# The opening GLU's first half on scale-only rows, with the adaLN shift added as a bias afterwards

**Profiler page.** One profiled execution on the slowest core, in us unless ns is written; L12 is line 12 of the kernel. 1 busy time (PEld: TensorE's weight loads), 2 busy tenths in 40 slices (PEclk: granted clock), 3 DMA queues, 4 the chain that ended last, 5 costly groups with the idle time before them and its releaser, 6 DMA issues.

```text
span 1188.4 us, 19065 instructions; the slowest of 8 cores (1185.0 to 1188.4 us)
## 1 busy us (share of the span) xinstructions
PE 1115.2 (94%) x6512; PEld 580.6 (49%) x6512; DVE 674.2 (57%) x1131; ACT 426.9 (36%) x754; POOL 162.6 (14%) x141
## 2 busy tenths in 40 slices
PE   1399999999999999999999999999999989999994
PEld 1265776444445677644444444444444434444441
DVE  6243766946653266588788767776045832210567
ACT  3231335834442233583466644556000034420000
POOL 4000011112100000111321021210150000003300
PEclk9999999999999999999999999999999989999998
DMA  9999776998646753398764694637955499554412
GB/s 214 151 170 174 112 104 88 178 183 160 72 72 92 109 88 46 50 176 156 125 121 97 125 155 108 124 72 172 183 78 99 94 209 169 84 83 72 71 54 88
DMA packets 151782, 141.93 MB, mean 119 GB/s; under 512 B 37860, under 2 KB 140516, under 8 KB 151432
## 3 DMA queue, kind: packets, MB, share of 16 engines
q0 software_dynamic: 104144, 86.65, 52.8%
q1 hardware_dynamic: 47544, 54.07, 16.6%
HBM read 202.04 MB, written 16.78 MB: 184 GB/s over the span
## 4 chain that ended last, share of the span: by engine, by line
PE 77%; DVE 11%; issue 5%; DMA 5%; ACT 1%; DVEq 0%; POOL 0%; another core or an unknown queue 0%; ACTq 0%; SPq 0%; POOLq 0%
PE bank L161 77%; DMA wada<-w_ada 4%; DVE slot L484 2%; DVE x1r L499 2%; DVE x1r L1122 1%; DVE gt L1120 1%; DMA y<-x1r 1%; DVE wo L1247 1%; DVE fT L1102 1%; PE bank L515 1%; DVE x L499 1%; DVE x L501 1%; DVE x L648 0%; DVEq L72 0%; ACT slot L489 0%
## 5 line engine op out<-in xcount | busy, mean ns | idle before, releaser
L161 PE MATMUL bank<-hT,wb 128*128 128x512 bf16 (+4 forms) x2304 | 414.7, 333 | 6.5 <-DVE hT L743 3.3
L161 PEld LDWEIGHTS bank<-hT,wb 128*128 128x128 bf16 x2304 | 222.2, 97 | 174.5 <-issue 15.2
L161 PE MATMUL bank<-h2T,wb 128*128 128x512 bf16 x1024 | 226.4, 381 | 6.6 <-ACT rr L1100 4.9
L161 PE MATMUL bank<-wb,fT 128*128 128x512 bf16 x1024 | 221.3, 379 | 1.0 <-ACT rr L1100 1.0
L161 PEld LDWEIGHTS bank<-h2T,wb 128*128 128x128 bf16 x1024 | 100.1, 98 | 127.7 <-issue 10.8
L161 PEld LDWEIGHTS bank<-wb,fT 128*128 128x128 bf16 x1024 | 100.2, 98 | 122.0 <-issue 1.5
L1102 DVE TENSOR_TENSOR fT<-rr 128x512 bf16<-128x512 bf16 x128 | 63.9, 514 | 98.9 <-ACT rr L1100 98.8
L1100 ACT ACTIVATE rr<-bank,pvec 128x512 bf16<-128x512 f32 x128 | 84.2, 683 | 97.4 <-PE bank L161 86.0
L489 ACT ACTIVATE slot<-slot,eps 128x1 f32<-128x1 f32 (+1 forms) x65 | 17.9, 291 | 275.4 <-DVE slot L486 257.4
L802 ACT ACTIVATE sg<-bank,pvec 128x396 f32<-128x396 f32 (+3 forms) x96 | 51.8, 541 | 93.1 <-PE bank L161 81.2
L1120 DVE TENSOR_TENSOR gt<-bank,g2b 128x512 f32<-128x512 f32 x32 | 21.7, 680 | 107.8 <-PE bank L161 107.8
(11 more groups left out here) (102 smaller groups left out, 1051.0 us busy)
## 6 DMA issues: line engine op xcount, KB each, us to landing
wb<-w_in POOLq DMA_DIRECT2D x18, 1024.0 KB, 14.4
wb<-w_up POOLq DMA_DIRECT2D x16, 1024.0 KB, 12.0
wb<-w_down POOLq DMA_DIRECT2D x16, 1024.0 KB, 9.8
wada<-w_ada POOLq DMA_DIRECT2D x12, 1024.0 KB, 21.2
wb<-w_in POOLq DMA_DIRECT2D x20, 512.0 KB, 11.3
xt<-xs SPq DMA_DIRECT2D x16, 512.0 KB, 12.4
x<-xs SPq DMA_DIRECT2D x16, 512.0 KB, 5.7
x1d<-x SPq DMA_DIRECT2D x16, 512.0 KB, 3.7
```

The lines of the kernel that those rows point to most:

```text
L161: inst = pe.h.matmul(out, lhsT, rhs, start=self.first, stop=last)
```

**Timings so far.**

| What | Before |
|---|---|
| Median time | 1190.25 us (1190.23 to 1190.26) |
| Profiled execution | 1189.46 us, span 1188.4 us (slowest core) |
| TensorE matmul busy | 1115.2 us, 94% of the span |
| VectorE busy; ScalarE busy | 674.2 us; 426.9 us |
| Chain that ended last, by engine | TensorE 77%, VectorE 11%, DMA 5% |
| Of it, from the start of the span | DMA of `wada`: 45.27 us from 4.70 us |
| Of it, the GLU | TensorE: 56.52 us from 63.71 us, to 120.23 us |
| `wada` transfers, issue to landing | median 21.2 us, at most 81.1 us |
| DMA from 0 to 100 us | mean 176 GB/s |

**Reference program.**

```python
mod = silu(c) @ w_ada + b_ada                 # (1, 6D), D = 1024
shift1, scale1, gate1, shift2, scale2, gate2 = split(mod, 6)
h = layernorm(x) * (1 + scale1) + shift1      # no learned parameters in this layernorm
z = h @ w_in + b_in                           # a_val | a_gate | b_gb | b_gc | b_x | g_a | g_b, 1024 columns each
u = a_val * sigmoid(a_gate)                   # the opening GLU
y_a = silu(layernorm(causal_conv31(u) + bias)) @ w_a_out + b_a_out
y_b = (b_gb * causal_conv3(b_gc * b_x)) @ w_b_out
merged = sigmoid(g_a) * y_a + sigmoid(g_b) * y_b
x = layernorm(alpha * x + (1 + gate1) * (merged @ w_o + b_o))
h = layernorm(x) * (1 + scale2) + shift2
out = layernorm(alpha * x + (1 + gate2) * (relu(h @ w_up + b_up)**2 @ w_down + b_down))
```

**Change tried.** The shift is taken out of the first half of block 0's GLU: `scale` writes the rows times (1 + scale1) into a second buffer `hs`, and `half` makes the two raw products from it and copies them as f32 out of PSUM. When the shift is there, its product with the same weights (64 matmuls of one column) is added to the input bias; `finish` applies bias, sigmoid and product to the raw sums during the second half of the GLU, which runs on `hT`, modulated as before. The order of transfers on the GpSimd queue becomes: scale1's `wada`, the first half's weights, shift1's `wada`, the second half's weights; the rows are loaded in three portions, the second and third once weights have landed. gate1's columns are loaded late in the GLU and used in the next stage; the later `wada` tiles follow at other steps.

```diff
@@ -376,7 +376,7 @@
     for b in range(NB):
         for g in range(2):
             for c_ in (1024 + g * 512, g * 512):
-                if b == 0 and g == 0:
+                if b == 0:
                     wtiles.append([(0, 256, wsrc2(w_in, c_)), (256, 512, wsrc2(w_in, c_ + 256))])
                 else:
                     wfull(w_in, 0, c_)
@@ -413,13 +413,14 @@
...
-    def ws_first():
+    def ws_first(mid):
         for i in range(NWB):
             ws["slot"][i] = ws["free"].pop(0)
         for i, x_ in ((0, 0), (1, 0), (0, 1), (1, 1)):
             ws_issue(i, (x_,))
-        for i in range(2, NWB):
-            ws_issue(i, (0, 1))
+        mid()
+        for i, x_ in ((2, 0), (3, 0), (2, 1), (3, 1)):
+            ws_issue(i, (x_,))
         ws["issued"] = NWB
 
     def ws_get():
@@ -476,6 +477,10 @@
...
+    shb = sb(OFF_TQ + 2432, [128, 8], BF16, "shb")
+    bfin = sb(OFF_TQ + 2464, [128, 8], F32, "bfin")
+    r_shb, r_bfin = newres("shb", OFF_TQ + 2432, 32), newres("bfin", OFF_TQ + 2464, 32)
 
 
...
@@ -691,45 +696,67 @@
 
 
     sp.dma(pvec, pvec_d, own("pvec"), writes=[r_pvec])
-    P1 = p1_setup(0, x_ring(0, [OFF_TMP + 12288] + [OFF_P + i * 4096 for i in range(4)] + [OFF_UR + i * 4096 for i in range(4)]),
+    P1 = p1_setup(0, x_ring(0, [OFF_TMP + 12288] + [OFF_H[1] + i * 4096 for i in range(4)] + [OFF_UR + i * 4096 for i in range(4)]),
                   [OFF_WT + i * 2048 for i in range(5)], True, 3)
...
-    for nt in (2, 3, 0, 1):
+    for nt in (2, 3):
         ada_load(nt, OFF_CB + nt * 8192, nt)
-    ws_first()
-    for nt in (4, 5):
-        ada_load(nt, OFF_H[1] + (nt % 2) * 8192, "h%d" % (nt % 2))
+    ws_first(lambda: [ada_load(nt, OFF_CB + nt * 8192, nt) for nt in (0, 1)])
     cst_f = sb(OFF_TMP + 1024, [128, 256], F32, "cstf")
     r_cstf = newres("cstf", OFF_TMP + 1024, 1024)
-    for i in range(9):
+    for i in range(4):
         P1["load"](i)
     for i in range(4):
         sp.dma(arow[i], rows_d[0:1, i * 512:(i + 1) * 512], own("arow%d" % i), writes=[r_arow[i]])
     sp.dma(cst_f, cst_d, own("cst"), writes=[r_cstf])
+    sp.wait_ev(wb_res[0][0].w)
+    for i in range(4, 7):
+        P1["load"](i)
+    sp.wait_ev(wb_res[1][0].w)
+    for i in range(7, 9):
+        P1["load"](i)
...
-    for i in range(11):
-        if i < 9:
-            P1["stats"](i)
-            P1["root"](i)
-        if 1 <= i < 10:
-            P1["norm"](i - 1)
-        if i >= 2:
-            P1["trans"](i - 2)
+    def ln0_tiles(lo_, hi_):
+        for i in range(lo_, hi_ + 2):
+            if i < hi_:
+                P1["stats"](i)
+                P1["root"](i)
+            if lo_ + 1 <= i <= hi_:
+                P1["norm"](i - 1)
+            if i >= lo_ + 2:
+                P1["trans"](i - 2)
+
+    ln0_tiles(0, 4)
     dve.op(lambda e: e.tensor_copy(cactb, cact.unsqueeze(2).broadcast_to([128, 8, 128])), reads=[r_cact], writes=[r_cactb])
     dve.op(lambda e: e.tensor_copy(cmask, cst_f), reads=[r_cstf], writes=[r_cmask])
     bi_ = brot.next()
-    ada_cols((2, 3, 0, 1), bi_)
+    ada_cols((2, 3), bi_)
     ada_mod(bi_, 0, SC1, True, r_mod1)
-    ada_mod(bi_, 8, SH1, False, r_mod1)
+
+    hs = sb(OFF_P, [128, KC, TW], BF16, "hs")
+    _g = new_group(fw, ["hs%d%s" % (c, x_) for c in range(3) for x_ in "ab"], OFF_P, OFF_P + HSZ)
+    r_hs = [(_g[2 * c], _g[2 * c + 1]) for c in range(3)]
+
+    def scale(c):
+        hT, rh = P1["hT"], P1["r_hT"]
+        r0_, r1_ = CH[c]
+        for kc in range(KC):
+            x_ = 0 if kc < 5 else 1
+            src_, dst_ = hT[:, kc, r0_ * PW:r1_ * PW], hs[:, kc, r0_ * PW:r1_ * PW]
+            rd = [rh[1 + t][x_] for t in range(r0_, r1_)] + [rh[0][x_], r_mod1]
+            if kc < 5:
+                dve.op(lambda e: e.tensor_scalar(dst_, src_, modT[:, SC1 + kc:SC1 + kc + 1], None, ALU.mult), reads=rd, writes=[r_hs[c][x_]])
+            else:
+                act.op(lambda e: e.activation(dst_, src_, AF.Identity, scale=modT[:, SC1 + kc:SC1 + kc + 1]), reads=rd, writes=[r_hs[c][x_]])
 
...
-    modulate(0)
+
+    RAW = [OFF_CB + 16384 + i * 3200 for i in range(5)] + [OFF_H[1] + i * 3200 for i in range(5)] + [OFF_TMP + 6144, OFF_TMP + 9344]
+    raw = {}
+
+    def half(j, c, wg, rg, wv, rv):
+        c0, n = CH[c][0] * PW, (CH[c][1] - CH[c][0]) * PW
+        off = RAW[len(raw)]
+        t_ = [sb(off + i * 1600, [128, 400], F32, "raw") for i in range(2)]
+        r_ = [newres("raw%d_%d" % (len(raw), i), off + i * 1600, 1600) for i in range(2)]
+        for i, (w_, rw) in enumerate(((wg, rg), (wv, rv))):
+            bi = brot.next()
+            grp = PEGroup(pe, bank_res[bi])
+            for kc in range(KC):
+                grp.mm(bank_ap[bi][:, 0:n], w_[:, kc, j * 128:(j + 1) * 128], hs[:, kc, c0:c0 + n], [rw[j // 2]] + list(r_hs[c]), last=(kc == KC - 1))
+            if i == 0:
+                act.op(lambda e: e.activation(t_[i][:, 0:n], bank_ap[bi][:, 0:n], AF.Identity), reads=[bank_res[bi]], writes=[r_[i]])
+            else:
+                dve.op(lambda e: e.tensor_copy(t_[i][:, 0:n], bank_ap[bi][:, 0:n]), reads=[bank_res[bi]], writes=[r_[i]])
+        raw[(j, c)] = (t_, r_)
+
+    def first_glu():
+        wg, rg, ig = ws_get()
+        wv, rv, iv = ws_get()
+        scale(0)
+        w4 = (wg, rg, wv, rv)
+        half(0, 0, *w4)
+        half(1, 0, *w4)
+        ln0_tiles(4, 7)
+        scale(1)
+        half(0, 1, *w4)
+        half(1, 1, *w4)
+        half(2, 0, *w4)
+        half(3, 0, *w4)
+        ln0_tiles(7, 9)
+        scale(2)
+        half(2, 1, *w4)
+        half(3, 1, *w4)
+        for j in range(4):
+            half(j, 2, *w4)
+        bi = brot.next()
+        ada_cols((0, 1), bi)
+        ada_mod(bi, 0, SH1, False, r_mod1)
+        dve.op(lambda e: e.tensor_copy(shb, modT[:, SH1:SH1 + 8]), reads=[r_mod1], writes=[r_shb])
+        bi = brot.next()
+        for i, (w_, rw) in enumerate(((wg, rg), (wv, rv))):
+            for j in range(4):
+                grp = PEGroup(pe, bank_res[bi])
+                for kc in range(KC):
+                    grp.mm(bank_ap[bi][:, 4 * i + j:4 * i + j + 1], w_[:, kc, j * 128:(j + 1) * 128], shb[:, kc:kc + 1], rw + [r_shb], last=(kc == KC - 1))
+        ws_release(ig)
+        ws_release(iv)
+        modulate(0)
+        for i, col in ((0, PV_BIN + 8), (1, PV_BIN)):
+            dve.op(lambda e: e.tensor_tensor(bfin[:, 4 * i:4 * i + 4], bank_ap[bi][:, 4 * i:4 * i + 4], pvec[:, col:col + 4], ALU.add),
+                   reads=[bank_res[bi], r_pvec], writes=[r_bfin])
 
 
     def token_mix(b, p1, off_p, off_mg, glu_side, xc_side, gb_side, merge_side, after_gb):
@@ -763,8 +844,7 @@
 
         u = sb(OFF_U, [128, KC, TW], BF16, "u")
         r_u = [[newres("u%d_%d" % (j, c), OFF_U + (j * TW + CH[c][0] * PW) * 2, (CH[c][1] - CH[c][0]) * PW * 2) for c in range(3)] for j in range(8)]
-        ur = sb(OFF_UR, [128, 4, 8, 2, PW], BF16, "ur")
-        r_ur = [new_group(fw, ["ur%d_%d" % (jb, c) for c in range(3)], OFF_UR + jb * 16 * PW * 2, OFF_UR + (jb + 1) * 16 * PW * 2) for jb in range(4)]
+        ur, r_ur = None, None
...
+        def relay(j, c):
+            jb = j // 2
+            dma_group(sp, [(ur[GC * r:GC * (r + 1), jb], u[:, 2 * jb:2 * jb + 2, r * PW:(r + 1) * PW]) for r in range(*CH[c])],
+                      own("ur%d_%d" % (jb, c)), reads=[r_u[2 * jb][c], r_u[2 * jb + 1][c]], writes=[r_ur[jb][c]])
+
+        def finish(j, c):
+            t_, r_ = raw.pop((j, c))
+            c0, n = CH[c][0] * PW, (CH[c][1] - CH[c][0]) * PW
+            act.op(lambda e: e.activation(t_[0][:, 0:n], t_[0][:, 0:n], AF.Sigmoid, bias=bfin[:, j:j + 1], scale=1.0),
+                   reads=[r_[0], r_bfin], writes=[r_[0]])
+            dve.op(lambda e: e.scalar_tensor_tensor(u[:, j, c0:c0 + n], t_[1][:, 0:n], bfin[:, 4 + j:5 + j], t_[0][:, 0:n], ALU.add, ALU.mult),
+                   reads=r_ + [r_bfin], writes=[r_u[j][c]])
+            mask_halo(u, r_u[j][c], j, c)
+            if j % 2 == 1:
+                relay(j, c)
+
         if b > 0:
             put_halo(0, u, r_u)
         n_ = 0
+        todo = []
         for g in range(2):
+            if b == 0 and g == 0:
+                first_glu()
+                todo = [(j, c) for c in range(3) for j in range(4)]
+                n_ = 12
+                continue
+            if ur is None:
+                ur = sb(OFF_UR, [128, 4, 8, 2, PW], BF16, "ur")
+                r_ur = [new_group(fw, ["ur%d_%d" % (jb, c) for c in range(3)], OFF_UR + jb * 16 * PW * 2, OFF_UR + (jb + 1) * 16 * PW * 2) for jb in range(4)]
             wg, rg, ig = ws_get()
             wv, rv, iv = ws_get()
             for c in range(3):
@@ -832,9 +937,9 @@
                     j = 4 * g + jj
                     pair(u, r_u, j, c, wg, rg, wv, rv, jj, AF.Sigmoid, 8, 0)
                     if j % 2 == 1:
-                        jb = j // 2
-                        dma_group(sp, [(ur[GC * r:GC * (r + 1), jb], u[:, 2 * jb:2 * jb + 2, r * PW:(r + 1) * PW]) for r in range(*CH[c])],
```

(27 more changed lines are left out.)

**Outcome.** Run time went up by 1.6%.

The changed kernel took 1210.28 us (median of 5 executions, 1208.62 to 1229.03), against 1190.25 us (1189.51 to 1193.72) before in the same comparison: 1.0158 times as long, 95% interval 1.0143 to 1.0172. The two longest of the five show a lower clock on four and on six of the eight cores and are not in the ratio; without them the changed kernel lies at 1208.62 to 1210.28 us, with a median of 1208.85. That is some 19 us slower, where 6 us less was forecast. The profiled execution took 1210.28 us, with a span of 1209.2 us.

The account below looks back on a forecast made before the run. TensorE was taken to bound the kernel once the opening GLU runs. The GLU would end near 110 instead of 120.23 us, 10 us earlier; moved gate columns return 4, net about 6: 1184 us, range 1177 to 1189.5.

Parts of the forecast that it names:

- the right mechanism for the gain: Opening GLU: scale weights, four row tiles and first input weights come first, moving the first matmul from 54.42 to near 28.
- the breaks: GLU's first half: interrupted because VectorE normalizes tiles only after its copies, holding TensorE to about 45, then to 62.
- the shift's cost: Between the GLU's halves: shift columns, bias matmuls and VectorE cost 4 to 5 us; second half starts near 80.
- the move of the gate columns: Gate columns, 1.90 us of matmuls plus 1 of bias row each, only move behind the GLU; 4 us come back.
- the start: First GLU matmul: 3.6 MB land near 20 us at 221 GB/s, four tiles end near 25, scaling 2.35, start near 28.
- the holds: GLU's first half: tiles 4 to 6 and scaling, 9 + 2.4, hold TensorE to about 45; tiles 7 and 8 to 62.
- the blocks: GLU's first half: 2.7 us per block; two end near 33, four at 56, two and four short ones about 75.
- The way to the other side: Second half's weights land 10 us later at 128 GB/s, VectorE is crowded, no GLU gain: 1193 us; slower had 0.08.
- Second half: GLU's second half: starts near 80, needs about 30 us, so the GLU ends near 110, 10 us earlier.
- its price of a block: GLU's first half: three column blocks at 396 columns took 8.15 us, so 2.7 each.
- VectorE has room for the deferred work in the second half: GLU's second half: the deferred sigmoids ride there, where VectorE has room; no size given.

**Why the prediction was wrong.**

The prediction had the right mechanism for the gain: with scale weights, four tiles and the first input weights at the head of the transfers, the first GLU matmul moved from 54.42 to 33.12 us, 21.3 us (26 were forecast). It also had the breaks, the shift's cost and the move of the gate columns in its sum. It was wrong on the sign because it undersized the start, the holds and the blocks, and left out two terms altogether: the slow start of TensorE behind each stop, and the late relays to the convolution. The way to the other side that it named, slow transfers of the second half's weights, is not what happened: from 84 to 88 us the DMA moved nothing more, and the second half began at 98.45 us behind VectorE.

**The main cause: the first half of the GLU is broken into three pieces, and each piece starts again slowly.** The breaks are VectorE's: its queue holds the copies of the raw blocks, then three tiles to normalize, then the scaling, so TensorE waits a whole normalization each time. In the changed kernel TensorE had no GLU matmul for 15.4 and 8.1 us while VectorE worked on tiles (the two holds), and for 5.2 us while the shift was worked out, 28.7 us together, more than the 21.3 us that the early start brought. With the rows loaded at once, the kernel took 1219.33 us with the tiles in three portions and 1197.45 us with all nine of them ahead of the GLU: the two breaks for tiles and the slow starts behind them cost 21.9 us, net of a start that is 2.8 us later without them.

Term by term, the forecast end of the GLU against the profile (110 and 129.6 us, a miss of 19.6):

| Term | Forecast us | Measured us |
|---|---|---|
| First GLU matmul | 28 | 33.1 |
| Two blocks | 5 | 8.1 |
| Hold for tiles 4 to 6 and scaling | 12 | 15.4 |
| Four blocks | 11 | 13.7 |
| Hold for tiles 7 and 8 | 6 | 8.1 |
| Two blocks and four short ones | 13 | 14.9 |
| Shift columns, bias matmuls, VectorE | 5 | 5.2 |
| Second half | 30 | 31.2 |

Of the miss, 5.1 us are the start, 5.5 the two holds, 8.9 the blocks, and 0.2 the shift.

- **The start was undersized.** The forecast let the rows and the scale weights, ahead of the first input weights, land near 20 us at 221 GB/s, so that VectorE's tiles and scaling set the start at 28. TensorE got the last scale weights at 27.77 us, and waited for the first input weights until 33.12; the 221 GB/s were those of the kernel before from 0 to 25 us, and the changed kernel's DMA moved 169 there.
- **The slow start behind each stop was not in the sum.** After a hold the granted clock was 0.50 (1.2 GHz), and the first block of 16 matmuls took 5.3 us instead of 2.7. The changed kernel has four such starts (at 33.1, 56.7, 78.4 and 98.5 us). Against 2.65 us for a long block and 1.8 for a short one, the four stretches behind them lose 2.8, 3.1, 2.4 and 2.8 us, 11 in all; the kernel before lost about 1.5 in its only start. That it is TensorE's standing, and not the block, its operands or the transfers, was shown by filling the first two holds with unused matmuls: the clock stayed at 1.00, the first block behind the first hold took 331 ns a matmul instead of 537, the stretch behind the second 12.72 us instead of 14.90, and the kernel some 5 us less (1204.31 us), though it did more work. The Trainium skill says in "TensorE: Matmul & The Clock Gate", section "Part 1: The HAM clock gate", that the slow clock is the default state and activity lifts it. The trace agrees, with 537 ns behind the hold and 331 a block later. The forecast took its price of a block from a row of 8.15 us that it divided by three. That row held 40 matmuls, two and a half blocks, and a slow start already. The price of a warm block came out right by accident, and the slow start was lost in it.
- **The holds were undersized.** The forecast counted tiles at the steady pace of 2.95 us, as in the long run of nine. A portion of three has no overlap at its ends: from the copy at 41.35 us to the end of the scaling at 56.4 VectorE needs 15 us, with transposes and evacuations in between that nothing hides. Late rows, which the chain of waits names with 13.36 us, were the rival; with the rows loaded at the start the hold lasted 14.5 us instead of 15.4, so that they were worth at most 1 us.
- **The relays were not thought of.** The forecast said that VectorE has room for the deferred work in the second half, and it has (TensorE runs through there); but a relay to the convolution's layout starts only when its blocks are finished, and the order, chunk by chunk over all four blocks, makes the third chunk of the first two blocks the ninth and tenth of twelve. They were finished at about 122 us, the relay was on its way from 125.47 to 139.47 us, and the convolution, which needs just these blocks first, waited 7.42 us and began with another slow start (its first 20 matmuls took 2.29 us instead of 1.28 and the next 16 took 4.05 instead of 2.84, 2.2 us together). With the blocks finished one after the other the wait disappeared, and the kernel took 1202.09 us, some 7 less than the changed kernel. Why this transfer took 14 us, where the relays' transfers land 6.8 us (median) behind their issue, is not shown; the other order repairs the wait whatever the cause of that.
- **The moved gate columns** cost 5.7 us where they now lie, and had cost the same before: they lie between 104.50 and 110.17 us there. They only move, as forecast. The forecast took 4 us for them, though its own prices, 1.90 us of matmuls and 1 of a bias row for each of the two tiles, come to 5.8.

The sum holds: 21.3 us gained at the start, 28.7 lost in the breaks, 9.5 more in slow starts, 5.7 of gates and 1.1 of a wait for weights no longer within the GLU, make its end 10 us later (9.4 measured). To these 9.4 the relay adds 6.8, the slow start of the convolution 2.2 and the gates 5.7: 24 us, and the convolution of the second block of rows does start 24.1 us later (448.0 against 423.9). Of these, 3 us come back in the rest of the kernel's span; that was not followed up.

With all tiles ahead of the GLU and the blocks finished in the other order, the kernel took 1186.91 us, 0.9967 times the time before (0.995 to 0.9984). So the breaks with their slow starts, and the order of the relays, are the whole of the loss against the kernel before; the change, without them, is worth about 4 us. With all tiles ahead of the GLU and the old order of finishing it took 1197.45 us, so neither repair alone was enough.

**What to carry to other kernels.**

An early start is worth only what the work can run through: before a stage is cut into pieces to start sooner, add up what the engine will wait at each cut, from the other engine's queue in program order, and a slow first block behind each stop (some 2.6 us here). When work is deferred, follow its result to the next reader and finish first what is read first. And where the chain of waits names a transfer, look at whether the engine that needs it was ready earlier; here it was not, and the transfer of 13.36 us cost at most 1.

**What the hardware showed that was not expected.**

After a hold of 8 us, in which TensorE did no more than the transposes of two tiles (16 short matmuls), the granted clock stood at 0.50, and the stretch behind it lost 2.4 us. Unused matmuls in the first two holds, 62 and 33 of them, gave back some 5 us of 1209. And the clock column can't be taken alone: from 32 to 36 us it read 1.00 while the matmuls took 536 ns each, as in the rows at 0.50; the durations show the slow block where the column doesn't. The Trainium skill, "TensorE: Matmul & The Clock Gate", section "Seeing it yourself", warns against trusting single records of the clock. This trace agrees, with 1.00 beside 536 ns.
